# The final result turned and stored inside the last block of a two-layer pair of transformer blocks

## The chip, the cores and the metric

One core of one Trainium2 chip. The metric is the device time of one launch in microseconds (us); lower is better.

## The reference

Two blocks of two layers each, for one sequence of 256 tokens and 1024 features, all in float32. The first block has a forgetting attention and a sparse attention mixer; the second has a gated recurrence and a latent attention mixer, each followed by a gated feed-forward network with a convolution over time. The change concerns the end of the last of these networks, whose sum with the residual is the output:

```python
D_MODEL, SEQ, D_FF, FFN_CONV = 1024, 256, 2816, 3

def _conv_ffn(h, w_up, conv_w, conv_b, w_down):
    S = h.shape[1]
    u = h @ w_up
    u_pad = jnp.pad(u, ((0, 0), (FFN_CONV - 1, 0), (0, 0)))
    y = conv_b.astype(u.dtype)
    for j in range(FFN_CONV):
        y = y + u_pad[:, j:j + S, :] * conv_w[j]
    gate, up = jnp.split(y, 2, axis=-1)
    return (jax.nn.silu(gate) * up) @ w_down

def second_block(x, positions, ...):
    ...
    for layer in range(DEPTH):                       # DEPTH = 2
        h = _rmsnorm(x, norm_mix[layer])
        ...
        x = x + y
        h = _rmsnorm(x, norm_ffn[layer])
        x = x + _conv_ffn(h, ffn_w_up[layer], ffn_conv_w[layer], ffn_conv_b[layer], ffn_w_down[layer])
    return x                                         # 1 x 256 x 1024, float32
```

## The kernel before

The stream x stays in SBUF with features on the partitions, as 8 chunks of 128 features by 256 tokens. Weights come as tiles of 1 MB through a ring; each is split into a high and a low part by ScalarE and VectorE, and each product is three TensorE passes over these parts. A network alternates pairs of up products with down products, which gather in four banks, B[4] to B[7], two chunks of features each. In the last down tile the chunks are finished in order, and after every second one VectorE adds the bank to x. In the last network nothing follows: the block ends there, and a block of its own turns x back so that tokens lie on the partitions (sixteen transposes into four banks), copies the banks with VectorE and stores two halves of 128 tokens.

Of the kernel before, what the change touches and what calls it, by code (L numbers as in the profile page):

```python
# [21 lines left out]
ACT = mybir.ActivationFunctionType  # L22
AX = mybir.AxisListType

P = 128
D = 1024
S = 256
TT = S // P
# [112 lines left out]
def build(nc, A, cst_dram, out, at):  # L141
    ctx = ExitStack()
    with ctx:
# [3 lines left out]
        def sem(name):  # L147
            return ctx.enter_context(nc.semaphore(name))

        B = [ctx.enter_context(nc.psum_tensor(f"bank{i}", [P, 512], F32)) for i in range(8)]  # L150
        x = sb("x", [P, DC, S])
        h = sb("h", [P, DC, S])
# [39 lines left out]
        memory = Memory()  # L192
# [5 lines left out]
        ident, ones = C("ident"), C("ones")  # L198
# [252 lines left out]
        def next_high(act, t0):  # L451

            high(act, t0)
            high(act, t0 + 1)
# [522 lines left out]
        down_done = sem("ffn_down_chunks_done")  # L977

        up_convolved = sem("ffn_up_convolved")

        def ffn_pair(pe, t, u, bank_wait, ready=None, later=0, half=None):

# [18 lines left out]
        def ffn(l, nrm, following, first, t0, sp_from, sp_to):  # L1001
# [52 lines left out]
            def last_down(pe):  # L1054
                t = t0 + 32
                in_parts(pe, t)
                pe.wait_ge(hidden, p0 + FC)
                w = parts(t, "p (k n) -> p k n", k=2, n=D)
                for o in range(DC):
                    for k in range(2):  # L1060
                        mm = product3(B[4 + o // 2][:, (o % 2) * S:(o % 2 + 1) * S],
                                      [v[:, k, o * P:(o + 1) * P] for v in w],
                                      [v[:, 20 + k, :] for v in (act_hi, act_lo)], False, k == 1,
                                      skip_group_check=True)
                    if o == DC - 1:
                        mm.then_inc(tile_done, 1)
                    elif o % 2:
                        mm.then_inc(down_done, 1)

            def tap(act, j, later=0):  # L1070

# [65 lines left out]
            with nc.Block() as block:  # L1137
                @block.sync
                def _(sp):
                    for t in range(sp_from, t0 + 5):  # L1140
                        load(sp, t)
                    with sp.Fori(0, NLOOP - 1) as i:
                        for off in range(5, 11):
                            load_ffn(sp, off, i)
                    for t in range(t0 + 5 + 6 * (NLOOP - 1), sp_to):
                        load(sp, t)

                @block.tensor
                def _(pe):
                    for b in range(4, 8):  # L1150
                        nc.tensor.matmul(B[b][:, :], zeros_bf[:, 0:P], zeros_bf[:, :], start=True, stop=False,
                                         skip_group_check=True)
                    ffn_pair(pe, pair_tile(1), u0 + 1, (u0 + 1) // 2, half=lambda: nrm.spread(pe))
                    with pe.Fori(0, NLOOP) as i:
                        for g in range(2):
                            pair(pe, 2 * g + 2, i)
                            pair(pe, 2 * g + 3, i)
                            step_down(pe, g, i)
                    for j in range(18, 22):
                        pair(pe, j)  # L1160
                    for g in (8, 9):
                        step_down(pe, g)
                    last_down(pe)
                    if following:
                        first_tile(pe)

                @block.scalar
                def _(act):
                    nrm.root(act)
                    high(act, t0 + 2)  # L1170
                    high(act, t0 + 3)
                    for j in range(2):
                        tap(act, j)
                        high(act, t0 + 4 + j)
                        gate(act, j)

                    def high_ahead(act, off, later):
                        if off < NTILE:
                            high(act, t0 + off, later)

                    def two_pairs(r, off, later=0):

                        for k in range(2):
                            tap(act, r + k, later)
                            high_ahead(act, off + k, later)
                            gate(act, r + k, later)
                        high_ahead(act, off + 2, later)

                    with act.Fori(0, NLOOP) as i:
                        for g in range(2):  # L1190
                            two_pairs(2 + 2 * g, 6 + 3 * g, i)
                    for g in range(2):
                        two_pairs(18 + 2 * g, 30 + 3 * g)
                    next_high(act, t0 + NTILE)
                    if following:
                        for i in range(4):
                            following.high(act, i)
                        for i in range(4):
                            following.square(act, i)
                        following.table(act)  # L1200

                @block.vector
                def _(dve):
                    nrm.finish(dve)
                    low(dve, nc.vector, t0 + 2)

                    def one_pair(j, off, later=0, more=()):

                        normed(dve, j, later)
                        if off < NTILE:  # L1210
                            low(dve, nc.vector, t0 + off, later)
                        convolve(dve, j, later)
                        for o in more:
                            if o < NTILE:
                                low(dve, nc.vector, t0 + o, later)
                        multiply(dve, j, later)

                    def two_pairs(r, off, later=0):
                        one_pair(r, off, later)
                        one_pair(r + 1, off + 1, later, more=(off + 2,))  # L1220

                    one_pair(0, 3)
                    one_pair(1, 4)
                    with dve.Fori(0, NLOOP) as i:
                        for g in range(2):
                            two_pairs(2 + 2 * g, 5 + 3 * g, i)
                    for g in range(2):
                        two_pairs(18 + 2 * g, 29 + 3 * g)
                    low(dve, nc.vector, t0 + NTILE)
                    for o in range(4):  # L1230
                        dve.wait_ge(tile_done, t0 + 33) if o == 3 else dve.wait_ge(down_done, downs + o + 1)
                        xs = x[:, 2 * o:2 * o + 2, :]
                        nc.vector.tensor_tensor(xs, B[4 + o][:, :].rearrange("p (a b) -> p a b", a=2), xs,
                                                ALU.add).then_inc(x_added, 1)
                        if following and o:
                            following.low(dve, o - 1)
                    if following:
                        following.low(dve, 3)
                    low(dve, nc.vector, t0 + NTILE + 1)
# [1656 lines left out]
        ffn(1, nrm_ffn1, None, None, T["ffn1"], T["ffn1"] + NSLOT + 2, NT)  # L2896


        memory.open()
        area = Area()  # L2900
        res = area(TT, D)
        res_turned, res_in, stored = sem("result_turned"), sem("result_placed"), sem("result_stored")
        with nc.Block() as block:  # L2903
            @block.tensor
            def _(pe):
                for i in range(4):
                    tt, half = i // 2, i % 2
                    for c in range(4):
                        mm = nc.tensor.transpose(B[i][:, c * P:(c + 1) * P],  # L2909
                                                 x[:, 4 * half + c, tt * P:(tt + 1) * P], ident)  # L2910
                    mm.then_inc(res_turned, 1)

            @block.vector
            def _(dve):
                for i in range(4):
                    dve.wait_ge(res_turned, i + 1)
                    nc.vector.tensor_copy(res[:, i // 2, (i % 2) * 512:(i % 2 + 1) * 512], B[i][:, :])\  # L2917
                        .then_inc(res_in, 1)

            @block.sync  # L2920
            def _(sp):
                for tt in range(TT):
                    sp.wait_ge(res_in, 2 * tt + 2)
                    sp.dma_start(out[0, tt * P:(tt + 1) * P, :], res[:, tt, :]).then_inc(stored, 16)
                sp.wait_ge(stored, 32)


_OUTS = [((1, 256, 1024), 'float32')]
_INS = ['x', 'norm_g', 'fox_w_in', 'fox_b_f', 'fox_w_out', 'nsa_w_in', 'nsa_pe_k', 'nsa_w_ck1', 'nsa_w_ck2',
# [26 lines left out]
```

## Time and profile before

| | us |
|---|---|
| time, median of 3 | 1068.56 (1067.45 to 1068.6) |
| profiled execution, its own time | 1070.83 |
| profiled execution, span | 1069.0 |
| TensorE busy with products (PE), share of the span | 1032.3, 97% |
| VectorE (DVE) busy | 765.0, 72% |
| ScalarE (ACT) busy | 550.5, 51% |

The span is the stretch that the profile covers, from its first to its last record. Times in the rows count from its start, so the end of the kernel is at 1069.0. PE is TensorE's products, PEld its weight loads, DVE VectorE, ACT ScalarE, and SPq the DMA issues of SyncE. Neighbouring instructions of one line are merged into one row of a timeline, with "x" and their number.

### The profile page before, as it was taken

What the parts mean: (1) busy time and instruction counts of PE and PEld (TensorE: products, weight loads), DVE (VectorE), ACT (ScalarE), POOL (GpSimd) and SP (SyncE); (2) the same over time, 40 slices, a digit from 0 to 9 for tenths busy, and PEclk for the clock granted to TensorE, in tenths of its full rate; (3) what the DMA queues carried; (4) which work ended last, traced back from release to release, by engine and by line L of the source; (5) the groups of instructions that cost most, each with busy time, mean ns of one, the idle gap of its engine ahead of it and who ended that gap; (6) DMA issues with size and microseconds to landing.
All of it is one profiled execution on the core that took longest, in us unless ns stands there. A gap on an engine that the chain in (4) does not pass through costs nothing. (4 is left out here: it accounts for less than half of the span.)

```text
span 1069.0 us, 20412 instructions
## 1 busy us (share of the span) xinstructions
PE 1032.3 (97%) x8210; PEld 971.8 (91%) x8210; DVE 765.0 (72%) x1292; ACT 550.5 (51%) x869; POOL 69.8 (7%) x54
## 2 busy tenths in 40 slices
PE   7999999999899999999999999999998899999997
PEld 5998899997677999999999999999997899999997
DVE  5765676867686667486576887787876659887785
ACT  4544455355555556543455545444765555545441
POOL 3000005000000320000011000000000420000000
PEclk8999999999999999999999999999999999999999
DMA  8544345792112455500264665666541247665741
GB/s 271 163 119 134 130 132 160 232 289 84 40 41 64 138 185 172 191 1 1 80 193 127 195 196 163 202 183 187 127 147 40 80 120 203 190 196 162 201 148 40
DMA packets 184142, 153.10 MB, mean 143 GB/s; under 512 B 12477, under 2 KB 176900, under 8 KB 184068
## 3 DMA queue, kind: packets, MB, share of 16 engines
q1 hardware_dynamic: 183858, 152.01, 47.4%
q8 instruction: 52, 0.85, 0.3%
q14 instruction: 22, 0.18, 0.1%
q10 hardware_dynamic: 210, 0.05, 0.0%
HBM read 148.91 MB, written 1.05 MB: 140 GB/s over the span
## 5 line engine op out<-in xcount | busy, mean ns | idle before, releaser
L447 PE MATMUL bank<-h_high,w_high 128*128 128x256 f32 x1312 | 378.8, 289 | 6.3 <-DVE ffn_normed L1090 2.6
L448 PE MATMUL bank<-h_low,w_high 128*128 128x256 f32 x1312 | 370.9, 283 | 0.0
L449 PE MATMUL bank<-h_high,w_low 128*128 128x256 f32 x1312 | 370.8, 283 | 0.0
L399 ACT ACTIVATE w_high<-ring 128x2048 fp32r<-128x2048 f32 x137 | 261.5, 1911 | 165.6 <-PE bank L449 161.3
L409 DVE TENSOR_TENSOR w_low<-ring,w_high 128x2048 fp32r<-128x2048 f32 x118 | 271.5, 2302 | 34.0 <-ACT w_high L399 33.8
L447 PEld LDWEIGHTS bank<-h_high,w_high 128*128 128x128 f32 x1312 | 251.0, 191 | 13.5 <-issue 9.9
L448 PEld LDWEIGHTS bank<-h_low,w_high 128*128 128x128 f32 x1312 | 251.3, 192 | 0.7 <-issue 0.5
L449 PEld LDWEIGHTS bank<-h_high,w_low 128*128 128x128 f32 x1312 | 251.2, 191 | 0.0
L447 PE MATMUL bank<-ffn_hidden_high,w_high 128*128 (+1 forms) x352 | 99.8, 283 | 2.0 <-DVE ffn_hidden_low L1123 2.0
L448 PE MATMUL bank<-ffn_hidden_low,w_high 128*128 (+1 forms) x352 | 99.6, 283 | 0.0
L449 PE MATMUL bank<-ffn_hidden_high,w_low 128*128 (+1 forms) x352 | 99.6, 283 | 0.0
L1077 ACT ACTIVATE ffn_conv<-ffn_normed,par 128x256 f32<-128x256 f32 x88 | 48.0, 593 | 67.4 <-DVE ffn_normed L1090 67.2
L1099 DVE SCALAR_TENSOR_TENSOR ffn_conv<-ffn_normed,par,ffn_conv 128x254 f32<-128x254 f32 (+1 forms) x176 | 77.1, 480 | 7.4 <-ACT ffn_conv L1077 2.3
L792 ACT ACTIVATE work<-bank,work 128x128 f32<-128x128 f32 (+1 forms) x112 | 47.7, 431 | 61.6 <-DVE work L774 48.4
L611 POOL TENSOR_TENSOR h<-h 128x512 f32<-128x512 f32 x15 | 38.3, 2552 | 492.0 <-ACT h L594 491.7
L447 PEld LDWEIGHTS bank<-ffn_hidden_high,w_high 128*128 128x128 f32 x352 | 67.6, 192 | 2.3 <-issue 2.3
L448 PEld LDWEIGHTS bank<-ffn_hidden_low,w_high 128*128 128x128 f32 x352 | 67.6, 192 | 0.0
L449 PEld LDWEIGHTS bank<-ffn_hidden_high,w_low 128*128 128x128 f32 x352 | 67.6, 192 | 0.0
L774 DVE TENSOR_REDUCE work<-bank 128x2 f32<-128x256 f32 (+2 forms) x64 | 32.4, 507 | 38.2 <-PE bank L759 37.9
L754 PE MATMUL bank<-work 128*128 128x256 f32 (+2 forms) x160 | 54.6, 441 | 1.9 <-ACT work L792 1.9
L418 DVE TENSOR_TENSOR w_low<-ring,w_high 128x1024 fp32r<-128x1024 f32 x40 | 48.6, 1220 | 7.1 <-ACT w_high L399 7.0
L447 PE MATMUL bank<-w_high,h_high 128*128 128x256 f32 x160 | 48.0, 300 | 2.9 <-DVE w_low L409 2.9
(353 smaller groups left out, 1767.2 us busy)
## 6 DMA issues: line engine op xcount, KB each, us to landing
ring<-in_ffn_w_up_dram SPq DMA_DIRECT2D x44, 1024.0 KB, 6.0
ring<-in_ffn_w_down_dram SPq DMA_DIRECT2D x22, 1024.0 KB, 5.0
ring<-in_fox_w_in_dram SPq DMA_DIRECT2D x16, 1024.0 KB, 5.7
ring<-in_hgrn_w_in_dram SPq DMA_DIRECT2D x16, 1024.0 KB, 5.5
ring<-in_nsa_w_in_dram SPq DMA_DIRECT2D x14, 1024.0 KB, 5.5
ring<-in_fox_w_out_dram SPq DMA_DIRECT2D x4, 1024.0 KB, 5.1
ring<-in_nsa_w_out_dram SPq DMA_DIRECT2D x4, 1024.0 KB, 5.2
ring<-in_hgrn_w_out_dram SPq DMA_DIRECT2D x4, 1024.0 KB, 5.1
```

The lines of the kernel that those rows point to most:

```text
L399: i = nc.scalar.activation(dst, src, ACT.Copy)
L409: ops.tensor_tensor(w_lo[:, t % NSLOT, :], ring[:, t % NSLOT, :], w_hi[:, t % NSLOT, :].bitcast(F32), ALU.subtract).then_inc(low_in[t % NS ...
L418: i = nc.vector.tensor_tensor(w_lo[:, t % NSLOT, q], ring[:, t % NSLOT, q], w_hi[:, t % NSLOT, q].bitcast(F32), ALU.subtract)
L447: nc.tensor.matmul(o, ah, bh, start=start, stop=False, **kw)
L448: nc.tensor.matmul(o, ah, bl, start=False, stop=False, **kw)
L449: return nc.tensor.matmul(o, al, bh, start=False, stop=stop, **kw)
L611: ops.tensor_tensor(h[:, 0:2, :], h[:, 0:2, :], h[:, 2 * i:2 * i + 2, :], ALU.add).then_inc(n_added, 1)
L754: nc.tensor.matmul(o, q, k, start=(i == 0), stop=False)
L774: i = nc.vector.tensor_reduce(least, self.bank(u), AX.X, ALU.min)
L792: i = nc.scalar.activation(pb[:, e, 0:unit["w"]], ps[:, e, :], ACT.Exp, scale=unit["scale"][1] if unit.get("scale") else -1.0, bias=self.l ...
L1077: i = nc.scalar.activation(y[:, j % 2, e, :], un[:, j % 2, e, :], ACT.Identity, scale=column(cw + 4 * FC, e, j, later), bias=column(cb, e, ...
L1099: i = nc.vector.scalar_tensor_tensor(out=dst, in0=un[:, j % 2, e, 0:S - back], scalar=column(cw + (2 - back) * 2 * FC, e, j, later), in1=d ...
```

## The change

The block of its own is taken out. In the last network, the turning is put between the down products of the last tile: after every second chunk from the fourth on, TensorE turns the quarter of the features that was finished one step earlier, and the last quarter follows the products. Each quarter has 256 features of all 256 tokens and fills one bank; ScalarE copies it into h, seen as 2 x 1024 per partition, and SyncE stores it, in pieces of 1 KB.

```diff
@@ -977,6 +977,8 @@
         down_done = sem("ffn_down_chunks_done")
 
         up_convolved = sem("ffn_up_convolved")
+        res = h[:, :, :].rearrange("p c t -> p (c t)").rearrange("p (t d) -> p t d", t=TT)
+        res_turned, res_in, stored = sem("result_turned"), sem("result_placed"), sem("result_stored")
 
         def ffn_pair(pe, t, u, bank_wait, ready=None, later=0, half=None):
 
@@ -1066,6 +1068,27 @@
                         mm.then_inc(tile_done, 1)
                     elif o % 2:
                         mm.then_inc(down_done, 1)
+                    if not following and o % 2 and o > 1:
+                        turn_result(pe, o // 2 - 1)
+
+            def turn_result(pe, i):
+
+                pe.wait_ge(x_added, 4 * l + i + 1)
+                for tt in range(TT):
+                    for c in range(2):
+                        mm = nc.tensor.transpose(B[i][:, (2 * tt + c) * P:(2 * tt + c + 1) * P],
+                                                 x[:, 2 * i + c, tt * P:(tt + 1) * P], ident)
+                mm.then_inc(res_turned, 1)
+
+            def place_result(act, i):
+                act.wait_ge(res_turned, i + 1)
+                nc.scalar.activation(res[:, :, i * 256:(i + 1) * 256], B[i][:, :].rearrange("p (t d) -> p t d", t=TT),
+                                     ACT.Copy).then_inc(res_in, 1)
+
+            def store_result(sp, i):
+                sp.wait_ge(res_in, i + 1)
+                sp.dma_start(out[0].rearrange("(t p) d -> p t d", p=P)[:, :, i * 256:(i + 1) * 256],
+                             res[:, :, i * 256:(i + 1) * 256]).then_inc(stored, 16)
 
             def tap(act, j, later=0):
 
@@ -1144,6 +1167,10 @@
                             load_ffn(sp, off, i)
                     for t in range(t0 + 5 + 6 * (NLOOP - 1), sp_to):
                         load(sp, t)
+                    if not following:
+                        for i in range(4):
+                            store_result(sp, i)
+                        sp.wait_ge(stored, 64)
 
                 @block.tensor
                 def _(pe):
@@ -1163,6 +1190,8 @@
                     last_down(pe)
                     if following:
                         first_tile(pe)
+                    else:
+                        turn_result(pe, 3)
 
                 @block.scalar
                 def _(act):
@@ -1192,6 +1221,9 @@
                     for g in range(2):
                         two_pairs(18 + 2 * g, 30 + 3 * g)
                     next_high(act, t0 + NTILE)
+                    if not following:
+                        for i in range(4):
+                            place_result(act, i)
                     if following:
                         for i in range(4):
                             following.high(act, i)
@@ -2896,34 +2928,6 @@
         ffn(1, nrm_ffn1, None, None, T["ffn1"], T["ffn1"] + NSLOT + 2, NT)
 
 
-        memory.open()
-        area = Area()
-        res = area(TT, D)
-        res_turned, res_in, stored = sem("result_turned"), sem("result_placed"), sem("result_stored")
-        with nc.Block() as block:
-            @block.tensor
-            def _(pe):
-                for i in range(4):
-                    tt, half = i // 2, i % 2
-                    for c in range(4):
-                        mm = nc.tensor.transpose(B[i][:, c * P:(c + 1) * P],
-                                                 x[:, 4 * half + c, tt * P:(tt + 1) * P], ident)
-                    mm.then_inc(res_turned, 1)
-
-            @block.vector
-            def _(dve):
-                for i in range(4):
-                    dve.wait_ge(res_turned, i + 1)
-                    nc.vector.tensor_copy(res[:, i // 2, (i % 2) * 512:(i % 2 + 1) * 512], B[i][:, :])\
-                        .then_inc(res_in, 1)
-
-            @block.sync
-            def _(sp):
-                for tt in range(TT):
-                    sp.wait_ge(res_in, 2 * tt + 2)
-                    sp.dma_start(out[0, tt * P:(tt + 1) * P, :], res[:, tt, :]).then_inc(stored, 16)
-                sp.wait_ge(stored, 32)
-
 
 _OUTS = [((1, 256, 1024), 'float32')]
 _INS = ['x', 'norm_g', 'fox_w_in', 'fox_b_f', 'fox_w_out', 'nsa_w_in', 'nsa_pe_k', 'nsa_w_ck1', 'nsa_w_ck2',
```

## Rows read from the trace of the kernel before

**Rows 1.** Timeline of the end: start us, us, engine, line, operation, count.
```profile
1061.38 0.28 PE L449 MATMUL bank<-ffn_hidden_high,w_low 128*128 128x256 f32 x1
1061.69 0.69 DVE L1233 TENSOR_TENSOR x<-bank,x 128x512 f32<-128x512 f32 x1 [0.74 <-PE bank L449]
...
1062.71 1.94 PE L2909 MATMUL bank<-cst,x 128*128 128x128 f32 x16 [1.05 <-PEq L1137]
1063.37 2.48 DVE L2917 COPY work<-bank 128x512 f32<-128x512 f32 x4 [0.99 <-PE bank L2909]
```

**Rows 2.** The output tensor: its stores, their landing; then one microsecond by windows.
```profile
L2924 SPq DMA_DIRECT2D out_dram<-work x2: 356/362/369, 1064.7 to 1065.9; - x2
...
DMA to landing us min/median/max: 2.7/2.7/2.8
...
1066.00:1067.00 1.00, 0.00 (x0) 0.00 (x0) 0.00 (x0) 0.00 (x0) 0.00 (x0) 1.00 0.99 397
```

**Rows 3.** Groups by line, page part 5: a ScalarE pass, mean ns of one.
```profile
L1077 ACT ACTIVATE ffn_conv<-ffn_normed,par 128x256 f32<-128x256 f32 x88 | 48.0, 593 | 67.4 <-DVE ffn_normed L1090 67.2
```

## The prediction

> The change acts only on the last 7.6 us of the kernel. Until the last down product TensorE sets the time, one product about every 0.12 us; after it a serial chain does: add, turn, copy, store.
>
> Before [rows 1], the last product ends at 1061.66, the last residual add at 1062.38, and the sixteen transposes begin only at 1062.71, at 0.12 us each. VectorE's four copies follow them from 1063.37 to 1065.85. The second store of 512 KB is issued at once and lands after 2.8 us, about 1068.6, having queued behind the first; while it does, the stores move 397 GB/s [rows 2]. The span ends 0.4 us after the landing.
>
> Added to the path: two quarters of transposes now stand between down products, 8 x 0.12 = 0.97 us, so the last product ends at about 1062.63. The third quarter hides under the last add, which ends at 1063.35. Then come one quarter of transposes, 0.66 us from its start to the start of the copy [rows 1], and ScalarE's copy. A 128x256 pass of ScalarE takes 0.59 [rows 3] and VectorE's copy of 128x512 about 0.68, so I estimate 0.8: the copy ends near 1064.85. The last store is 256 KB with an empty queue: 512 KB landed in 2.7 us, and half of it is worth 0.66 us at 397 GB/s [rows 2], so 2.05 us, landing near 1066.95; with 0.4 us the span ends at 1067.35 instead of 1069.0.
>
> Sum: +0.97 on TensorE against -2.6 behind the last add (6.62 to 4.0 us), about -1.65 us, or 1066.9 us. That is 0.15%, just inside the 0.2% band.
>
> The strongest way to the other side is that the 1 KB pieces of the strided quarter stores, twice as many per byte, make the last store land in 5 us instead of 2, which puts the time at about 1069.9 us.
>
> I predict 1066.9 us, with a range of 1066.1 to 1067.9 us; chances: faster 0.25, within 0.2% 0.71, slower 0.04.

## The result and the profile after

| | before | after |
|---|---|---|
| time, median of 22 runs each, us | 1069.38 | 1067.06 |
| ratio of the times, with 95% interval | | 0.998 (0.9971 to 0.9989) |
| profiled execution, its own time, us | 1070.83 | 1068.36 |
| its span, us | 1069.0 | 1066.5 |
| start of the first of the four last residual adds, us | 1057.45 | 1056.79 |
| from there to the end of the span (the tail), us | 11.55 | 9.71 |

The change makes the kernel about 0.2% faster, and the interval excludes no change. The code ahead of the tail is the same in both kernels, so the tail, 1.84 us shorter, is the measure of the change; the other 0.66 us between the two spans had been gained before it began, as said at the end. The first of the four last adds, from which the tail is counted, was before:

```profile
1057.45 0.69 DVE L1233 TENSOR_TENSOR x<-bank,x 128x512 f32<-128x512 f32 x1 [1.92 <-PE bank L449]
```

The timeline of the end after the change, TensorE's products and the rest in two fences, answers to [rows 1]. The columns are start, duration, engine, line, operation, count, and what ended the idle time before:

```profile
1057.84 0.28 PE L449 MATMUL bank<-ffn_hidden_high,w_low 128*128 128x256 f32 x1
1057.96 0.60 PE L1079 MATMUL bank<-cst,x 128*128 128x128 f32 x4
1058.31 0.36 PE L447 MATMUL bank<-ffn_hidden_high,w_high 128*128 128x256 f32 x1
1058.51 0.28 PE L448 MATMUL bank<-ffn_hidden_low,w_high 128*128 128x256 f32 x1
```

Without the turning, line 448 would start 0.24 us after line 449, two steps of 0.12 us. It starts after 0.67 us. One quarter between the products therefore costs 0.43 us, and two of them stand there.

```profile
1056.79 0.69 DVE L1265 TENSOR_TENSOR x<-bank,x 128x512 f32<-128x512 f32 x1 [1.92 <-PE bank L449]
...
1059.22 5.12 SPq L1090 DMA_DIRECT2D out_dram<-h  x4
...
1061.70 0.60 PE L1079 MATMUL bank<-cst,x 128*128 128x128 f32 x4
1061.90 0.69 DVE L1265 TENSOR_TENSOR x<-bank,x 128x512 f32<-128x512 f32 x1 [1.17 <-PE bank L449]
1062.33 0.60 ACT L1085 ACTIVATE h<-bank 128x512 f32<-128x512 f32 x1 [1.27 <-PE bank L1079]
1062.64 0.66 PE L1079 MATMUL bank<-cst,x 128*128 128x128 f32 x4 [0.35 <-DVE x L1265]
1063.34 0.60 ACT L1085 ACTIVATE h<-bank 128x512 f32<-128x512 f32 x1 [0.41 <-PE bank L1079]
```

The third quarter is turned (1061.70) and copied (1062.33) around the last add, which runs from 1061.90 to 1062.59. Only the fourth quarter is left behind it: turned from 1062.64, copied from 1063.34 to 1063.94. The last add starts 5.11 us after the first, against 4.24 before.

The output tensor's stores after the change answer to [rows 2]. The first line has the duration of an issue, and the first and last start:

```profile
L1090 SPq DMA_DIRECT2D out_dram<-h x4: 372/376/387, 1059.2 to 1064.0; - x4
...
DMA to landing us min/median/max: 2.1/2.1/2.2
```

And the DMA rows of the stretch from 1058 to 1070 us, forty equal slices of 0.3 us (the share of the DMA engines that was busy, in tenths, and what they moved):

```profile
DMA  0020000896000698000499299400000000000000
GB/s 0 0 55 0 0 0 0 300 345 229 0 0 0 215 355 297 7 0 0 143 348 338 79 345 352 144 0 0 0 0 0 0 0 0 0 0 0 0 0 0
```

The four stores are four separate bursts (the first non-zero slices, near 55 GB/s, are a load of instructions). The third burst runs from 1063.7 into the slice that starts at 1064.6, and the data of the last store, issued at 1064.0, follow only then, as the first store's (issued at 1059.2) follow its issue by some 0.9 us. So the last store waits for nothing: it lands 2.1 to 2.2 us after its issue, like the others, near 1066.1, 0.4 us before the end.

The groups by line in the stretch from 1055 us on have the copy's price (busy in total, mean ns of one), beside the ScalarE pass of half the size in [rows 3]:

```profile
L1085 ACT ACTIVATE h<-bank 128x512 f32<-128x512 f32 x4 | 2.4, 597 | 7.9 <-PE bank L1079 7.9
```

### The profile page after: what moved, and what is told of

Read it like the earlier page. It is cut to its first block and busy times, and to the rows that moved or that the text cites. A ratio compares the mean times of both kernels' runs of the same rounds, so it can differ in the third digit from the quotient of the medians.

```text
span 1066.5 us, 20401 instructions
## 1 busy us (share of the span) xinstructions
PE 1031.3 (97%) x8208; PEld 971.0 (91%) x8210; DVE 762.1 (71%) x1288; ACT 552.6 (52%) x873; POOL 69.6 (7%) x54
```

## The experiments

All tails are measured as above, from the start of the first last add to the end of the span. Each tail is read from one profiled execution, and spans are shown to 0.1 us, so a difference of two tails is known to about 0.1 us. Each kernel's edit is shown against the kernel after the change; "..." marks lines left out.

**All four turns behind the last product.**

```diff
-                    if not following and o % 2 and o > 1:
-                        turn_result(pe, o // 2 - 1)
...
                     else:
-                        turn_result(pe, 3)
+                        for i in range(4):
+                            turn_result(pe, i)
```

> The tail is measured from the start of the first of the four last residual adds to the end of the span: 11.55 us before, 9.71 after the change. Theory (the gain comes from quarters that need not wait for the last add, not from where TensorE turns them): with all four turns behind the last product, the last add starts 0.87 us earlier (4.24 us after the first instead of 5.11), three quarters are turned under it, and ScalarE's four copies of 0.60 follow one another, so the last copy ends 7.2 us after the first add (7.15 with the change) and the tail is 9.7 to 10.0 us. Rival (the placing between the products is the gain): most of the gain goes, tail 11.2 or more.

```profile
1056.80 0.69 DVE L1264 TENSOR_TENSOR x<-bank,x 128x512 f32<-128x512 f32 x1 [1.92 <-PE bank L449]
...
1060.85 1.91 PE L1077 MATMUL bank<-cst,x 128*128 128x128 f32 x16
1061.05 0.69 DVE L1264 TENSOR_TENSOR x<-bank,x 128x512 f32<-128x512 f32 x1 [0.75 <-PE bank L449]
1061.49 2.06 ACT L1083 ACTIVATE h<-bank 128x512 f32<-128x512 f32 x4 [7.86 <-PE bank L1077]
1062.11 1.98 SPq L1088 DMA_DIRECT2D out_dram<-h  x4
...
L1088 SPq DMA_DIRECT2D out_dram<-h x4: 392/440/492, 1062.1 to 1063.6; - x4
...
DMA to landing us min/median/max: 2.2/2.6/3.0
```

These lines are its timeline and its stores. The tail was 10.20 us (the span ends at 1067.0): the rival is out, since most of the gain, 1.35 of 1.84 us, stays without any turn between products. But the theory's range was missed by 0.2 us, in two steps that partly cancel. The four copies took 2.06 us together instead of 2.5, so the last one ended 6.75 us after the first add, earlier than with the change (7.15). The last store landed only 3.0 us after its issue, because the four stores now came at once and queued:

```profile
DMA  0020000000000000199999999991000000000000
```

It is the first row of the same view of the same stretch: one block of ten full slices of 0.3 us. Turning between the products costs 0.87 us of TensorE and gives back 1.36, in that copies and stores are spread: net 0.49 us. Behind the start of the last add, the last copy ends after 2.04 us with the change and after 2.50 here, and the last store lands 2.1 us after its issue against 3.0. The ratio of the times was 0.9972 (0.9961 to 0.9983), which overlaps that of the change; the times cannot rank the two, the tails do.

**The old order inside the last block.** Sixteen turns by tokens behind the last add, VectorE's copies and two stores of 128 tokens, as before, but without the block boundary.

```diff
...
-                pe.wait_ge(x_added, 4 * l + i + 1)
-                for tt in range(TT):
-                    for c in range(2):
...
+                pe.wait_ge(x_added, 4 * l + 4)
+                tt, half = i // 2, i % 2
+                for c in range(4):
+                    mm = nc.tensor.transpose(B[i][:, c * P:(c + 1) * P],
+                                             x[:, 4 * half + c, tt * P:(tt + 1) * P], ident)
...
+                nc.vector.tensor_copy(res[:, i // 2, (i % 2) * 512:(i % 2 + 1) * 512],
+                                      B[i][:, :]).then_inc(res_in, 1)
...
+                sp.dma_start(out[0, i * P:(i + 1) * P, :], res[:, i, :]).then_inc(stored, 16)
...
```

> The turning, VectorE's copies and the two stores of before in their old order, but inside the last network's block. Theory (the block boundary costs only the 0.33 us between the last add and the first transpose, of which 0.05 stays): tail 11.27 us against 11.55 before and 9.71 with the change. Rival (the boundary, with what all engines wait for there, is the larger part of the gain): tail 10.6 or less.

Timeline:

```profile
1055.23 0.69 DVE L1260 TENSOR_TENSOR x<-bank,x 128x512 f32<-128x512 f32 x1 [1.93 <-PE bank L449]
...
1059.48 0.69 DVE L1260 TENSOR_TENSOR x<-bank,x 128x512 f32<-128x512 f32 x1 [0.74 <-PE bank L449]
1060.23 1.97 PE L1077 MATMUL bank<-cst,x 128*128 128x128 f32 x16 [0.79 <-DVE x L1260]
```

The turns start 0.06 us after the add ends (1060.17), against 0.33 before. The span ended at 1066.6: tail 11.37 us, ratio 0.9997 (0.9985 to 1.0009). The theory had 11.27, the rival 10.6 or less, so the rival is out: the boundary is worth 0.2 us, a small part.

**Two stores of half the features.**

```diff
-                sp.wait_ge(res_in, i + 1)
-                sp.dma_start(out[0].rearrange("(t p) d -> p t d", p=P)[:, :, i * 256:(i + 1) * 256],
-                             res[:, :, i * 256:(i + 1) * 256]).then_inc(stored, 16)
+                sp.wait_ge(res_in, 2 * i + 2)
+                sp.dma_start(out[0].rearrange("(t p) d -> p t d", p=P)[:, :, i * 512:(i + 1) * 512],
+                             res[:, :, i * 512:(i + 1) * 512]).then_inc(stored, 16)
...
```

> The change, but with two stores of 512 KB (halves of the features, pieces of 2 KB) instead of four of 256 KB. Theory (behind the last copy the size of the last store counts): the last copy ends 7.15 us after the first add as with the change, the last store lands 2.7 to 2.8 us after its issue instead of 2.1, tail 10.3 to 10.4. Rival (the last landing is a fixed cost, or small pieces cost as much as they save): tail 9.8 or less.

The first add started at 1056.65 and the span ended at 1067.0: tail 10.35 us, as the theory had it, with a ratio of 0.999 (0.9976 to 1.0004). Its stores:

```profile
L1090 SPq DMA_DIRECT2D out_dram<-h x2: 378/384/391, 1061.0 to 1063.8; - x2
...
DMA to landing us min/median/max: 2.8/2.8/2.8
```

Doubling the last store costs 0.64 us of the tail.

**The quarters in a block of their own.** The change's four functions, called in a new block behind all residual adds.

```diff
...
+            if not following:
+                with nc.Block() as block:
+                    @block.tensor
+                    def _(pe):
+                        for i in range(4):
+                            turn_result(pe, i)
...
```

> The change's quarters, ScalarE's copies and quarter stores, but in a block of their own behind all residual adds. Theory (the quarters gain most by being turned and copied before the last add): 4.24 to the last add, 0.69 for it, 0.33 for the boundary, 0.66 to the first copy, four copies of 0.62, then 2.56 to the end: tail 10.9 to 11.1. Rival (ScalarE's faster copies and the smaller stores are the gain, wherever they stand): tail 10.2 or less.

Timeline and stores:

```profile
1058.75 0.69 DVE L1254 TENSOR_TENSOR x<-bank,x 128x512 f32<-128x512 f32 x1 [1.93 <-PE bank L449]
...
1064.68 2.06 ACT L1083 ACTIVATE h<-bank 128x512 f32<-128x512 f32 x4 [9.11 <-PE bank L1077]
1065.30 1.98 SPq L1088 DMA_DIRECT2D out_dram<-h  x4
```

The span ended at 1070.2: tail 11.45 us, nearly that of before, ratio 0.9995 (0.9982 to 1.0008). The rival is out: quarters, ScalarE and smaller stores are worth 0.1 us where they stand behind everything. The expected 10.9 to 11.1 was too low, for the reason met above: the four stores are issued one close behind the other and queue. The copies took 2.06 us where 2.5 were expected, but from the end of the last copy (1066.74) to the end of the span it was 3.46 us instead of 2.56. From the first store's issue to the end of the span it is 4.9 us here (1065.30 to 1070.2) and 4.9 us in the kernel with the turns behind the products (1062.11 to 1067.0).

**The turns behind the last add, inside the block.** The edit that puts all turns behind the products, and one wait changed with it; only the wait is shown.

```diff
...
-                pe.wait_ge(x_added, 4 * l + i + 1)
+                pe.wait_ge(x_added, 4 * l + 4)
...
```

> All four turns behind the products, as in the run where they stood there, inside the same block, with quarters, ScalarE's copies and quarter stores; but every turn waits for the last residual add. Tail from the start of the first add to the end: 11.45 us with a block of its own, 10.2 with the turns free to begin under the last add. Theory (turning, copying and storing ahead of the last add is what the block of its own lacked): 4.24 to the last add, 0.69 for it, 0.06 to the turns, 0.66 to the first copy, 2.06 for the four copies, 3.0 from the last issue to the landing, 0.4: tail 11.0 to 11.3. Rival (the boundary is the difference): tail 10.2 to 10.5.

```profile
1058.32 0.69 DVE L1264 TENSOR_TENSOR x<-bank,x 128x512 f32<-128x512 f32 x1 [1.92 <-PE bank L449]
...
1062.57 0.69 DVE L1264 TENSOR_TENSOR x<-bank,x 128x512 f32<-128x512 f32 x1 [0.74 <-PE bank L449]
1063.32 1.97 PE L1077 MATMUL bank<-cst,x 128*128 128x128 f32 x16 [0.78 <-DVE x L1264]
1064.01 2.06 ACT L1083 ACTIVATE h<-bank 128x512 f32<-128x512 f32 x4 [8.86 <-PE bank L1077]
1064.63 1.97 SPq L1088 DMA_DIRECT2D out_dram<-h  x4
```

The timeline shows the chain add, turn, copy, store in a row. The span ended at 1069.5: tail 11.18 us, inside the theory's range. It ran once, in 1071.28 us beside 1070.61 for the kernel before, so it has no ratio and the tail alone speaks. This one wait is worth 0.98 us (11.18 against 10.20), the boundary 0.27 (11.45 against 11.18). The first store's issue to the end is 4.9 us once more.

**VectorE's copies.**

```diff
...
-                nc.scalar.activation(res[:, :, i * 256:(i + 1) * 256], B[i][:, :].rearrange("p (t d) -> p t d", t=TT),
-                                     ACT.Copy).then_inc(res_in, 1)
+                nc.vector.tensor_copy(res[:, :, i * 256:(i + 1) * 256],
+                                      B[i][:, :].rearrange("p (t d) -> p t d", t=TT)).then_inc(res_in, 1)
...
+                        if not following and o:
+                            place_result(dve, o - 1)
...
```

> The change with VectorE's copies in place of ScalarE's, each behind the residual add that follows it. Theory (ScalarE is not part of the gain): the last copy starts as the last quarter is turned, takes 0.69 instead of 0.60, and the tail is 9.75 to 9.9 us against 9.71. Rival (VectorE's adds and copies get in each other's way, which ScalarE avoids): the last copy starts late and the tail is 10.2 or more.

```profile
1057.28 0.69 DVE L1262 TENSOR_TENSOR x<-bank,x 128x512 f32<-128x512 f32 x1 [1.92 <-PE bank L449]
...
1063.01 0.68 DVE L1085 COPY h<-bank 128x512 f32<-128x512 f32 x1
1063.15 0.66 PE L1079 MATMUL bank<-cst,x 128*128 128x128 f32 x4 [0.35 <-DVE x L1262]
1063.84 0.69 DVE L1085 COPY h<-bank 128x512 f32<-128x512 f32 x1
```

VectorE's third copy ends at 1063.69, while the last quarter is still being turned (to 1063.81), so the last copy starts without a wait for VectorE, at 1063.84. The span ended at 1067.1: tail 9.82 us, inside the theory's range and 0.11 more than with ScalarE, which is about what the reading allows. The choice of ScalarE is nearly none of the gain. This kernel too ran once, in 1068.92 us beside the same 1070.61.

## Why the prediction was right

The main cause of the measured outcome: a quarter of the result (256 of the 1024 features) needs only its own residual add, and the change no longer makes it wait for the last one. Two quarters are turned, copied and their stores issued before the last add begins; the third is turned and copied around it, its copy ending 0.34 us behind the add. So one quarter's turn, its copy and a store of 256 KB that queues behind nothing set the end. From the end of the last add to the end of the kernel it was 6.62 us before and 3.91 after; the last add itself stands 0.87 us later for it. The tail, from the start of the first of the four last residual adds to the end, went from 11.55 to 9.71 us.

In a chain of kernels that differ by one step each, the 1.84 us divide like this (one profiled execution each; a step is known to about 0.1 us, so the first could be nothing):

| kernel | tail, us | step, us |
|---|---|---|
| before | 11.55 | |
| quarters, ScalarE's copies, four stores, in a block of their own | 11.45 | -0.10 |
| the same inside the last network's block, all behind the last add | 11.18 | -0.27 |
| each quarter's turn waits for its own add only, behind the products | 10.20 | -0.98 |
| two quarters turned between the products (the change) | 9.71 | -0.49 |

- **The delay of the products.** Forecast: the eight transposes of two quarters, put between the last products, delay them by 0.97 us. Measured: the last add starts 5.11 us after the first instead of 4.24, so 0.87, a tenth less.
- **Behind the last add.** Forecast: one quarter's turn, ScalarE's copy and one store, 4.0 us, measured 3.91. The turn took 0.70 from its start to the copy (0.66 forecast), the last store landed after 2.1 us (2.05 forecast), the end came 0.4 later (as forecast). The copy was mis-sized: 0.8 us estimated from a ScalarE pass of half the size at 0.59 and VectorE's copy at 0.68, and measured at 0.60. With twice the elements of that pass it took no longer, so the pass was a poor scale.
- **The sum.** Forecast -1.65 us, in the tail -1.84: 0.10 of the difference is the shorter delay of the products and 0.09 the part behind the last add, where the copy gave 0.20 and the other steps took half of it back. The time moved by 2.3 us, to 1067.06 for 1066.9 forecast, and the ratio of 0.998 (0.9971 to 0.9989) holds the tail's 1.84 us (0.9983). That the time came out within 0.2 us of the forecast is in part luck: the forecast started from 1068.56, the median of three runs, 0.8 us below the median of 22, and the time fell by 0.7 us more than forecast, so the two nearly cancel. The likeliest outcome was given as a change within 0.2%; the measured ratio stands on that line, and its interval lies on both sides of it.
- **The way to the other side.** The strongest way to a slower kernel was that stores in pieces of 1 KB make the last store land in 5 us. It landed in 2.1. The forecast took these pieces for twice as many per byte as before; they are four times as many, since the old stores moved rows of 4 KB: the trace has 256 large packets for the 1 MB of before and 1024 after. Their cost is real: in the kernel with the quarters in a block of their own they moved 334 and 350 GB/s (mean 342), against 397 and 422 (mean 410) for the 4 KB pieces of before, 17% less. But in a single store of 256 KB that is little, as an estimate from these rates 0.77 us against 0.64; it counts where all four stores form one stream. Windows of one microsecond of that kernel, then of the kernel before (PE, PEld, DVE, ACT and POOL busy, granted clock, DMA share, GB/s):

```profile
1067.00:1068.00 1.00, 0.00 (x0) 0.00 (x0) 0.00 (x0) 0.00 (x0) 0.00 (x0) 1.00 1.05 334
1068.00:1069.00 1.00, 0.00 (x0) 0.00 (x0) 0.00 (x0) 0.00 (x0) 0.00 (x0) 1.00 1.03 350
```

```profile
1067.00:1068.00 1.00, 0.00 (x0) 0.00 (x0) 0.00 (x0) 0.00 (x0) 0.00 (x0) 1.00 1.03 422
```

The Trainium skill, "DMA: Bandwidth & Descriptors", section "Why small descriptors are slow (HBM only)", gives each packet a fixed overhead of about 3 cycles beside one cycle per 32 bytes. By that, as an estimate from this page of the Trainium skill, 1 KB pieces would run 7% slower than 4 KB ones; the windows agree in the direction, with more than that (342 against 410 GB/s).

What the prediction did not name is the stream of stores as a limit of its own. It told of the queue only as a delay of the old second store behind the first, and even that is hardly in the trace: the two landed 2.7 and 2.8 us after their issues. Three kernels that issue the four stores one close behind the other (all turns behind the products, all behind the last add, all in a block of their own) end 4.9 us after the first issue, and their last store lands 3.0 us after its own. Before, the two old stores took 4.3 us from the first issue to the end. With the quarters alone, in a block behind the last add, the first store goes out 0.69 us earlier than before (6.55 us after the first add against 7.24), and the longer stream takes 0.6 of it back; that is why they gained only 0.1 us. With turns between the products the stores come apart, the last one lands in 2.1 us, and the last copy ends 2.04 us after the start of the last add instead of 2.50; that is why this pays although it delays the products by 0.87 us.

Not part of the tail: 0.66 us of the difference of the two spans. In both kernels the code up to there is the same, and the first of the last adds started anywhere from 1055.23 to 1058.75 us in the eight kernels profiled. The difference is one between executions, and it stands early: the same ScalarE pass over a weight tile starts at 25.69 us before and at 24.71 after, 0.98 us ahead, of which 0.66 are left at the tail. Windows of the two profiled executions, before first, then after:

```profile
15.00:20.00 5.00, 4.41 (x20) 4.42 (x21) 3.41 (x2) 3.57 (x4) 4.71 (x3) 0.50 1.02 297
20.00:25.00 5.00, 5.00 (x38) 5.00 (x36) 1.53 (x2) 0.00 (x0) 1.38 (x1) 0.82 0.72 215
```

```profile
15.00:20.00 5.00, 4.18 (x24) 4.18 (x25) 3.41 (x2) 3.81 (x4) 4.71 (x3) 0.71 1.01 272
20.00:25.00 5.00, 4.53 (x37) 4.47 (x37) 1.93 (x3) 0.59 (x3) 2.24 (x3) 0.95 0.75 230
```

The third number from the end is TensorE's granted clock: from 15 to 20 us it stood at the lower level, 1.2 GHz, all the time before, and only part of it after. Over whole runs with a mean granted clock of 0.998, the spans were 1067.23 us before (mean of 7), 1065.04 with the change (11), 1065.5 with the turns behind the products (4) and 1065.97 with two half stores (4): the order of the tails. (The old order inside the last block and the quarters in a block of their own have one such run each, 1066.7 both, also between.) That the first difference is 2.2 us and not 1.84 is left open; the clock is known only to 0.001, about 1 us.

## What to carry to other kernels

In a serial tail, look for what the last producer really holds back: here each quarter of the result needed only its own residual add, and waiting for that alone was worth 0.98 us, 1.25 with the boundary of the block. Count the stores as a stream with its own length, from the first issue on (here 4.9 us to the end of the kernel for 1 MB in pieces of 1 KB, 4.3 in pieces of 4 KB), and not only as a landing time behind the last copy. Work put between the last products of a busy engine can pay although it delays them, as long as it takes more off the chain behind them (0.87 us against 1.36 here).

## What the hardware showed that was not expected

- Four transposes of 128x128 put between products of 128x256 cost TensorE 0.43 us, little less than the 0.48 they take at their own pace of 0.12 us each; changing between the two kinds had no visible price of its own.
- ScalarE's copy of 128x512 from a bank took 0.60 us, and four in a row 2.06 us, so that each followed the one before by 0.49. VectorE took 0.68 to 0.69 for one and 2.48 for four.
- A store of 256 KB on an empty queue landed 2.1 us after its issue and one of 512 KB 2.8 us after, so 0.7 us per 256 KB and, as an estimate from these two (in pieces of 1 and 2 KB), about 1.4 us that do not depend on the size. The Trainium skill, "DMA: Bandwidth & Descriptors", section "Anatomy of one DMA — SWDGE (gpsimd) path", has a fixed part of about 2.0 us and 436 GB/s for copies issued by GpSimd. By these figures, as an estimate from that page of the Trainium skill, the 256 KB would land in 2.6 us; these stores are SyncE's, and the measured 2.1 decides for them.
